# A mixture of experts: sixteen experts with 64 token slots, sixteen with 32, placed on the chip by their number of tokens

### What is the reference?

```python
D_MODEL, SEQ, N_GROUPS, EXPERTS_PER_GROUP, TOP_K_IN_GROUP, D_EXPERT = 1024, 256, 4, 8, 2, 256

def hierarchical_moe(u, w_group_router, b_group_router, w_expert_router, b_expert_router, w_gate, w_up, w_down):
    ...
    g_val, g_idx = lax.top_k(g_probs, 1)
    ...
    e_val, e_idx = lax.top_k(in_probs, TOP_K_IN_GROUP)
    e_val = e_val / jnp.sum(e_val, axis=-1, keepdims=True)
    weights = g_val * e_val
    expert_id = g_idx * EXPERTS_PER_GROUP + e_idx
    combine = jnp.einsum("tk,tke->te", weights, jax.nn.one_hot(expert_id, N_EXPERTS, dtype=jnp.float32)).astype(t.dtype)
    out = jnp.zeros_like(t)
    for e in range(N_EXPERTS):
        hid = jax.nn.silu(t @ w_gate[e].astype(t.dtype)) * (t @ w_up[e].astype(t.dtype))
        out = out + combine[:, e:e + 1] * (hid @ w_down[e].astype(t.dtype))
    return out.reshape(bsz, s, d)

def reference(x, ...):
    h = x
    for l in range(DEPTH):
        h = h + token_mixer(rms_norm(h, g_mix[l]), ...)
        h = h + hierarchical_moe(rms_norm(h, g_ffn[l]), ...)
    return rms_norm(h, g_final)
```

### What was edited?

The experts of the mixture get places. The first six experts keep places 0 to 5 (FIXED); the others are put in order of their number of tokens by a comparison of all pairs on VectorE and four small products on TensorE, which also carry the token ranks over to the places. Places 0 to 15 have 64 slots, places 16 to 31 have 32. The wide places run as before, in four groups of two blocks; the narrow ones in two groups of two blocks, four experts side by side in each block, 32 columns each. SyncE reads the expert of each place from SBUF (`order_e`) before it issues that place's loads. A second round is run if an expert has over 64 tokens or if more than WIDE - FIXED = 10 of the others have over 32. The extra place holds unit 8 and not unit 20. The token ranks are spread over the slots by products with the whole rank matrix and no longer by way of `rank_q`.

```diff
-NQ = NE // QUAD
...
-SPAN = 4
-SPAN_UNITS = SPAN * UNITS
-EXTRA = 20
+EXTRA = 8
+PAIRS = NE // 2
+SPAN_UNITS = PAIRS // 2 * 3
+
+
+WIDE = NE // 2
+WIDE_GROUPS, GROUPS = WIDE // QUAD, WIDE // QUAD + (NE - WIDE) // (2 * QUAD)
+WIDE_BLOCKS, BLOCKS = 2 * WIDE_GROUPS, 2 * GROUPS
+
+FIXED = 6
+SECOND = 512.0
...
+        def block_experts(b):
+            return (2 * b, 2) if b < WIDE_BLOCKS else (WIDE + 4 * (b - WIDE_BLOCKS), 4)
+
+        def pairs_done(b):
+
+
+            return b if b < WIDE_BLOCKS else WIDE_BLOCKS + 2 * (b - WIDE_BLOCKS)
...
-            def load_unit(g, n, quarters=range(4)):
-
-                pair, part = n % UNITS // 3, n % 3
+            def load_unit(n, quarters=range(4), experts=None):
+
+                part = n % 3
+                experts = experts or (n // 3 * 2, n // 3 * 2 + 1)
                 dst, full = (extra[:, :, :], extra_full) if n == EXTRA else (unit(n % RING), ex_full[n % RING])
                 for quarter in quarters:
                     j, h = quarter // 2, quarter % 2
-                    e = g % NQ * QUAD + (2 * pair + j)
+                    e = experts[j]
...
+                if n == EXTRA + RING:
                     return
                 before = n - (SPAN_UNITS if n == EXTRA else RING)
-                g, pair, part = first + before // UNITS, before % UNITS // 3, before % 3
+                pair, part = first * (PAIRS // 2) + before // 3, before % 3
                 if part < 2:
-                    sp.wait_ge((pe_gu_half, pe_gu)[part], g * 2 + (pair + 1))
+                    sp.wait_ge((pe_gu_half, pe_gu)[part], pair + 1)
                 else:
-                    sp.wait_ge(pe_down, g * 2 + (pair + 2))
+                    sp.wait_ge(pe_down, pair + 2)
+
+            def placed(at):
+                return nc.values_load(order_e[0:1, bass.ds(at, 1)], engines=[ENG.SP], min_val=0, max_val=NE - 1)
...
+            load_unit(EXTRA)
+
+            sp.wait_ge(dve_order, 1)
             for n in range(RING, SPAN_UNITS):
                 if n != EXTRA:
+                    experts = [placed(n // 3 * 2 + j) for j in range(2)]
                     place_free(0, n)
-                    load_unit(n // UNITS, n)
+                    load_unit(n, experts=experts)
...
+            with loop(ENG.SP, 1, n_rounds * 2) as i:
                 for n in range(SPAN_UNITS):
-                    place_free(i * SPAN, n)
-                    load_unit(i * SPAN + n // UNITS, n)
+                    experts = [placed(i % 2 * (NE // 2) + (n // 3 * 2 + j)) for j in range(2)]
+                    place_free(i, n)
+                    load_unit(n, experts=experts)
...
-            link(gp.memset(pair_row[:, :, :], 0.0))
-            link(gp.affine_select(out=pair_row[:, :, :].rearrange("q a (b s) -> q (a b) s", b=2),
-                                  in_=pair_row[:, :, :].rearrange("q a (b s) -> q (a b) s", b=2),
-                                  compare_op=ALU.not_equal, fill=1.0, base=0,
-                                  pattern=[[-1, QUAD], [0, SLOTS]], channel_multiplier=1))
+            link(gp.memset(block_row[:, :, :], 0.0))
+            for first, step, width in ((0, 2, SLOTS), (WIDE_BLOCKS, 4, SLOTS // 2)):
+                last = WIDE_BLOCKS if first == 0 else BLOCKS
+                rows = block_row[:, first:last, :].rearrange("q b (h s) -> q b h s", s=width)
+                link(gp.affine_select(out=rows, in_=rows, compare_op=ALU.not_equal, fill=1.0,
+                                      base=0 if first == 0 else -WIDE,
+                                      pattern=[[-step, last - first], [-1, step], [0, width]], channel_multiplier=1))
+
+
+            link(gp.iota(place_k[:, 0:1], pattern=[[0, 1]], base=0, channel_multiplier=1,
+                         allow_small_or_imprecise_dtypes=True))
+            link(gp.memset(place_k[:, 1:2], -1.0))
+            link(gp.affine_select(out=place_k[:, 1:2], in_=place_k[:, 1:2], compare_op=ALU.is_ge, fill=0.0,
+                                  base=-FIXED, pattern=[[0, 1]], channel_multiplier=1))
+            link(gp.iota(place_k[:, 2:3], pattern=[[0, 1]], base=NE, channel_multiplier=-1,
+                         allow_small_or_imprecise_dtypes=True))
+            gp.affine_select(out=place_k[:, 2:3], in_=place_k[:, 2:3], compare_op=ALU.is_ge, fill=float(NE - FIXED),
+                             base=FIXED, pattern=[[0, 1]], channel_multiplier=-1).then_inc(gp_place, 1)
...
                                                    scalar=1.0, in1=mask[:, tc, :], op0=ALU.add, op1=ALU.mult))
             v.wait_ge(dve_step, last)
-            v.tensor_scalar(rank[:, :, NE:], rank[:, :, 0:QUAD], -float(SLOTS), None, ALU.add
-                            ).then_inc(dve_rank, 1)
-            def fill_sel(q):
+            v.scalar_tensor_tensor(out=rt[:, 11, :, :], in0=rt[:, 8, :, :], scalar=SECOND, in1=rt[:, 9, :, :],
+                                   op0=ALU.mult, op1=ALU.add).then_inc(dve_rank, 1)
+
+
+            counts = ps[:, 6, 2 * NE:3 * NE]
+            link(v.scalar_tensor_tensor(out=place[:, 0, :], in0=counts[0:NE, :], scalar=float(NE), in1=desc[0:NE, :],
+                                        op0=ALU.mult, op1=ALU.add))
+            link(v.tensor_tensor(place[:, 1, :], place[:, 0, :], ident[0:NE, 0:NE], ALU.mult))
+            link(v.tensor_reduce(place_c[:, 0:1], place[:, 1, :], AX, ALU.add))
+            link(v.tensor_scalar(place[:, 1, FIXED:], place[:, 0, FIXED:], place_c[:, 0:1], None, ALU.is_gt))
+            link(v.tensor_reduce(place_c[:, 1:2], place[:, 1, FIXED:], AX, ALU.add))
+            link(v.tensor_scalar(place_c[:, 2:3], place_c[:, 1:2], place_k[:, 1:2], place_k[:, 2:3], ALU.mult, ALU.add))
+            v.tensor_scalar(place[:, 2, :], desc[0:NE, :], place_c[:, 2:3], None, ALU.is_equal).then_inc(dve_place, 1)
+
+            def fill_sel(u, ranks):
+                wide = u < WIDE_GROUPS
+                first, n = (QUAD * u, QUAD) if wide else (WIDE + 2 * QUAD * (u - WIDE_GROUPS), 2 * QUAD)
                 for tc in range(TC):
                     ins = v.tensor_tensor(
-                        sel[:, tc, :].rearrange("p (e s) -> p e s", s=SLOTS),
-                        bcast(rank[:, tc, q].rearrange("p (e a) -> p e a", a=1), 2, SLOTS),
-                        bcast(iota_s[:, :].rearrange("p (a s) -> p a s", a=1), 1, QUAD), ALU.is_equal)
+                        sel[:, tc, :].rearrange("p (e s) -> p e s", e=n),
+                        bcast(ranks[:, tc, first:first + n].rearrange("p (e a) -> p e a", a=1), 2, 2 * P // n),
+                        bcast(iota_s[:, 0:2 * P // n].rearrange("p (a s) -> p a s", a=1), 1, n), ALU.is_equal)
                 return ins
 
-            v.wait_ge(dve_rank, 1)
-            fill_sel(slice(0, QUAD)).then_inc(dve_sel, 1)
-
-            link(v.tensor_reduce(stat[:, 12:13], ps[:, 6, 2 * NE:3 * NE], AX, ALU.max))
-            link(v.tensor_scalar(stat[:, 13:14], stat[:, 12:13], float(SLOTS), 1.0, ALU.is_gt, ALU.add))
+            fill_sel(0, rt[:, 9, :, :]).then_inc(dve_sel, 1)
+            v.wait_ge(pe_rankT, 1)
+            v.tensor_copy(rankT0[:, :], ps[0:NE, 7, 0:T]).then_inc(dve_rankT0, 1)
+
+
+
+            link(v.tensor_reduce(stat[:, 12:13], counts, AX, ALU.max))
+            link(v.tensor_scalar(rt[:, 6, 0, FIXED:], counts[:, FIXED:], float(SLOTS // 2), None, ALU.is_gt))
+            link(v.tensor_reduce(stat[:, 13:14], rt[:, 6, 0, FIXED:], AX, ALU.add))
+            link(v.tensor_scalar(stat[:, 13:14], stat[:, 13:14], float(WIDE - FIXED), None, ALU.is_gt))
+            link(v.scalar_tensor_tensor(out=stat[:, 13:14], in0=stat[:, 12:13], scalar=float(SLOTS),
+                                        in1=stat[:, 13:14], op0=ALU.is_gt, op1=ALU.max))
+            link(v.tensor_scalar(stat[:, 13:14], stat[:, 13:14], 1.0, None, ALU.add))
             for k in range(2, T // SLOTS):
                 link(v.scalar_tensor_tensor(out=stat[:, 13:14], in0=stat[:, 12:13], scalar=float(k * SLOTS),
                                             in1=stat[:, 13:14], op0=ALU.is_gt, op1=ALU.add))
             v.tensor_copy(rounds[:, :], stat[:, 13:14]).then_inc(rounds_ready, 1)
...
+            v.wait_ge(pe_place, 1)
+            v.tensor_copy(order_e[:, :], ps[0:1, 7, T:T + NE]).then_inc(dve_order, 1)
+            ranks2 = ps[:, 7, T + NE:T + 3 * NE].rearrange("p (t e) -> p t e", t=TC)
+            v.tensor_scalar(secondT[:, :], ps[0:NE, 7, 0:T], SECOND - 0.5, -SECOND, ALU.is_gt, ALU.mult).then_inc(dve_step, 1)
+            n[0] += 1
+            link(v.tensor_scalar(rt[:, 11, :, :], ranks2, SECOND - 0.5, None, ALU.is_gt))
+            link(v.scalar_tensor_tensor(out=rank[:, :, 0:NE], in0=rt[:, 11, :, :], scalar=-SECOND, in1=ranks2,
+                                        op0=ALU.mult, op1=ALU.add))
+            v.tensor_tensor(rankT[:, :], secondT[:, :], ps[0:NE, 7, 0:T], ALU.add).then_inc(dve_rankT, 1)
+            step(v.tensor_scalar(rank[:, :, NE:], rank[:, :, 0:QUAD], -float(SLOTS), None, ALU.add))
```

(157 more changed lines are left out.)

55 lines of the change are left out of this document (25 added, 30 removed).

### What did one profiled run look like?

How to read it: one execution, slowest core, us unless ns; L and a number is a source line. 1 busy time by engine, 2 the same in 40 slices (tenths; PEclk the granted TensorE clock), 3 DMA queues, 4 the chain that set the end, 5 groups by cost and what they waited for, 6 DMA issues and landing times.

```text
span 511.8 us, 8136 instructions
## 1 busy us (share of the span) xinstructions
PE 494.0 (97%) x3151; PEld 352.5 (69%) x3151; DVE 245.4 (48%) x524; ACT 228.4 (45%) x327; POOL 145.2 (28%) x78
## 2 busy tenths in 40 slices
PE   7999999989999999999989999999999999999993
PEld 6899999979998999999753534535353353535431
DVE  3679999998697037874732111121212211121223
ACT  5745566569785576452441411314132231412314
POOL 3669788872685860061000000000000000000000
PEclk8999999989999999999999999999999999999998
DMA  8686888542743658589879999899999999999002
GB/s 297 210 248 209 278 285 291 174 164 64 198 166 112 206 191 289 190 303 356 298 275 371 413 409 409 338 331 411 407 410 410 408 410 410 410 409 367 0 0 82
DMA packets 70870, 143.37 MB, mean 280 GB/s; under 512 B 6253, under 2 KB 45197, under 8 KB 70842
## 3 DMA queue, kind: packets, MB, share of 16 engines
q1 hardware_dynamic: 70840, 142.98, 76.1%
q10 hardware_dynamic: 2, 0.00, 0.0%
HBM read 141.91 MB, written 1.05 MB: 279 GB/s over the span
## 4 chain that ended last, share of the span: by engine, by line
PE 87%; DVE 3%; DMA 3%; ACT 3%; SPq 3%; issue 1%; DVEq 0%
PE ps L1342 22%; PE ps L1138 12%; PE ps L1140 12%; PE ps L1139 12%; PE ps L1379 11%; PE ps L1294 6%; PE ps L1325 6%; SPq L367 1%; PE ps L1176 1%; PE ps L1189 1%; DMA gffn<-in_g_ffn 1%; SPq L370 1%; DVE hg L914 1%; DMA ring<-in_w_in 1%; DMA bufB<-in_conf_ln_b 1%; PE ps L1352 1%
## 5 line engine op out<-in xcount | busy, mean ns | idle before, releaser
L466 POOL TENSOR_TENSOR ring_r<-ring,ring_r 128x1024 fp32r<-128x1024 f32 x58 | 140.3, 2446 | 85.4 <-ACT ring_r L513 85.4
L1138 PE MATMUL ps<-u_hi,ring_r 128*128 128x256 f32 x368 | 104.6, 284 | 1.2 <-ACT gateA L521 0.6
L1140 PE MATMUL ps<-u_hi,ring_r 128*128 128x256 f32 x368 | 104.2, 283 | 0.0
L1139 PE MATMUL ps<-u_lo,ring_r 128*128 128x256 f32 x368 | 104.2, 283 | 0.0
L825 DVE SCALAR_TENSOR_TENSOR ps<-cpad,par,ps 128x256 f32<-128x256 f32 x232 | 92.0, 479 | 1.1 <-ACT ps L540 1.1
L1342 PE MATMUL ps<-ring,xslot 128*64 128x512 f32 x384 | 85.1, 594 | 0.0
L513 ACT ACTIVATE ring_r<-ring 128x2048 fp32r<-128x2048 f32 x35 | 66.8, 1909 | 18.0 <-DMA ring<-in_w_rnn_out 8.0
L1138 PEld LDWEIGHTS ps<-u_hi,ring_r 128*128 128x128 f32 x368 | 70.6, 192 | 1.8 <-POOL ring_r L466 0.9
L1033 DVE SCALAR_TENSOR_TENSOR y_lo<-ps,wslot,y_hi 128x1024 fp32r<-128x1024 f32 x16 | 20.5, 1284 | 105.5 <-ACT y_hi L698 105.5
L1139 PEld LDWEIGHTS ps<-u_lo,ring_r 128*128 128x128 f32 x368 | 70.6, 192 | 0.0
L1140 PEld LDWEIGHTS ps<-u_hi,ring_r 128*128 128x128 f32 x368 | 70.6, 192 | 0.0
(11 more groups left out here) (226 smaller groups left out, 768.6 us busy)
## 6 DMA issues: line engine op xcount, KB each, us to landing
ring<-in_w_in SPq DMA_DIRECT2D x24, 1024.0 KB, 5.6
ring<-in_w_gate SPq DMA_DIRECT2D x48, 512.0 KB, 8.1
ring<-in_w_up SPq DMA_DIRECT2D x48, 512.0 KB, 9.0
ring<-in_w_down SPq DMA_DIRECT2D x40, 512.0 KB, 8.2
ring_high<-in_w_gate SPq DMA_DIRECT2D x16, 512.0 KB, 7.8
ring_high<-in_w_up SPq DMA_DIRECT2D x16, 512.0 KB, 8.7
ring_high<-in_w_down SPq DMA_DIRECT2D x16, 512.0 KB, 8.0
ring<-in_w_rnn_out SPq DMA_DIRECT2D x4, 1024.0 KB, 5.0
```

What stands on the lines that cost most here:

```text
L466: gp.tensor_tensor(ring_r[:, MIX_SLOT + k % SEG, cols], ring[:, MIX_SLOT + k % SEG, cols], ring_r[:, HI_SLOT + k % SEG, cols].bitcast(F32) ...
L1138: pe.matmul(dst, w_hi(k), x_hi(k), start=(k == 0), stop=False)
L1139: pe.matmul(dst, w_hi(k), x_lo(k), start=False, stop=False)
L1140: last = pe.matmul(dst, w_lo(k), x_hi(k), start=False, stop=(k == KC - 1))
```

### What were the times without the change?

| | before |
|---|---|
| times of three executions | 514.04, 514.54 and 994.12 us (median 514.54) |
| the profiled execution | 513.87 us, span 511.8 us |
| PE busy | 494.0 us (97%) |
| VectorE, ACT, GpSimd busy | 245.4, 228.4, 145.2 us |
| DMA | 143.37 MB, mean 280 GB/s |
| the chain that ended last | PE 87% of the span |
| of it gate-up / down products of the experts | 22% / 11% |

### What happened to the run time?

Change in run time: -3.6%.

| | before | after |
|---|---|---|
| median of the undisturbed executions | 514.09 us (514.04 to 514.54) | 495.75 us (494.05 to 496.5) |
| ratio, 95% interval | | 0.964 (0.961 to 0.967) |
| the profiled execution | 513.87 us, span 511.8 us | 496.5 us, span 494.7 us |
| PE busy | 494.0 us (97%) | 439.3 us (89%) |
| DMA | mean 280 GB/s | mean 290 GB/s |

The time fell by 18.3 us; 488 us had been forecast, in a range of 481 to 498. One execution of the kernel before, of 994.12 us, is left out as disturbed. First the page after: TensorE's row by slices, its granted clock, the DMA row, the rate, and the chain by engine and line.

The account below looks back on a forecast made before the run. The prediction took the weights to bind: 39 units at 409 GB/s land at about 472 us, the last block ends near 477, a 10.2 us tail gives 487, and 1 us for GpSimd's setup 488 us; range 481 to 498.

Parts of the forecast that it names:

- A second round: Strongest rival: over ten of 26 freely placed experts above 32 tokens; adds 246 us, about 734 us; called unlikely, slower 0.05.
- the case without fourfold overlap: Narrow groups: four of 32 columns overlap no better than two, 2 x 51.6 us; TensorE ends at 485, time 496 us.
- A narrow group costs as much as a wide one, since four instructions of 32 columns overlap: Mixture on TensorE: a narrow group again takes 30.5 us if the overlap is twice as good; TensorE then needs 183 us.
- The last weights land at about 472 us: Mixture's late loads: 39 units, 81.8 MB, 200 us at 409 GB/s, the last landing at about 472 us.
- 268.3 + 3: Start of late loads: first pair's gate-up ended at 268.3 us before; some 3 us later from small operations in VectorE's routing chain.
- Five microseconds from the last landing to the last product: Mixture's end: after landing at about 472, second half of gate-up, scatter, transposes and down end near 477 us.
- last block: Term from the last landing, about 472 us, to the end of the last block's remaining work, near 477 us.
- 1 us allowed for GpSimd's added setup: Last term of the sum: 1 us for GpSimd's added setup, from 487 to 488 us.
- tail: After the mixture's last products: 10.2 us to the kernel's end, as before the change, giving 487 us.

### Why was the forecast right, and where it was off?

The forecast was that with two of the eight groups' gathers and scatters gone the weights, and no longer TensorE, set the end: 488 us, range 481 to 498; measured 495.75 us, a fall of 18.3 us. The mechanism held; the sum was 8 us short. For the case without fourfold overlap the forecast had 496 us. That this is the measured time is chance: the overlap held.

**The main cause, shown.** Before, TensorE set the end of the mixture, 244.4 us without a gap; with the weights that are loaded during the mixture cut to half their bytes the kernel before still took 514.95 us. The change takes a quarter of the groups out of TensorE's work, and then the weights set the end. The changed kernel's mixture lasts 224.65 us on TensorE (259.54 to 484.19 us), in which it waits 33 us for weights that arrive at 409 GB/s. With half their bytes the changed kernel took 478.17 us, and with half their bytes, full packets and no reads of the places on SyncE 468.14 us. So the gain is the part of TensorE's work that lay above the transfers, and no more.

**"A narrow group costs as much as a wide one, since four instructions of 32 columns overlap" was right, and hardly mattered.** 64 instructions took 7.00 us where 32 wide ones take 7.02 us. With the gate-up products of two experts run ahead of those of the other two, TensorE was busy 24 us longer, and the kernel took 498.16 us, 2.4 us more: 18 us of that work went into time in which TensorE had waited for weights (14.7 us of waits were left of 33.1). So most of what this overlap saves ends as idle time. What the 18.3 us come from is then, as an estimate, mainly gathering and scattering six times rather than eight: a wide group of 30.5 us holds 9.5 us beside its gate-up and down products, which makes 19 us for two groups; with no more than two abreast, TensorE would end at 259.5 + 4 x 30.5 + 2 x 51.6 = 484.7 us, and the weights let it end at 484.2. No run took the overlap from the down products as well. The Trainium skill, TensorEngine Tiling (Array Packing), section Theoretical Speedup, puts a small dimension of at most 32 at up to 4x against 2x for 64; the trace agrees for these products (109 ns an instruction against 219).

**"The last weights land at about 472 us" was 6.6 us early.** This is the term that was too small. The first load after the preloaded ones went out at 271.2 us, as forecast (268.3 + 3), though by luck: the routing chain became 3.8 us longer and not 3, and the router's logits were done 1.5 us earlier. But the sum then took 409 GB/s from the first moment to the last byte. In the first stretch a load can go only when TensorE frees a place, and between 271 and 290 us the rate was 162, 269, 341, 317 and 397 GB/s: 5.9 MB where 7.8 would have gone, 4.6 us. At the end the transfers ran out slowly (84 GB/s from 476 to 478 us), and the last one, issued at 462.1 us, took 16.5 us to land, at 478.6 us: some 3 us after full speed would have ended them. That the first stretch counts in full is read from the trace; the run that started the loads earlier lost as much in another place and fell by 1.5 us at most. The Trainium skill, DMA: Bandwidth & Descriptors, section Where 436 GB/s comes from, says that about 358 GB/s from memory binds such loads; here one core held 408 to 410 GB/s for 180 us, so the measurement decides.

**"Five microseconds from the last landing to the last product" held: 5.5.** The last block did not wait for that landing. It started at 468.6 us with its first weights; those of the second half of its gate-up landed at 473.6 us (issued at 458.2 us, 15.5 us to land), and from there the rest took 10.6 us. TensorE had stood idle for 15 us when the first weights came, its granted clock was at 0.50, the 1.2 GHz level, and 0.62 on average from 468 to 474 us. The gate-up took 8.97 us there and 7.00 us in the first narrow block. Such a start at the lower level followed each of the three waits. The Trainium skill, TensorE: Matmul & The Clock Gate, section What's actually happening, names the same two levels, idle and busy; the trace agrees. The lower clock cost little here: with the second weights at 473.6 us and half a gate-up at 3.5 us, the gate-up could not have ended before 477.1 us at the full clock, and it ended at 477.6 us (an estimate from these rows).

**Span and time.** The forecast added up the profile's span and gave the sum as the time. The profiled execution was 2.1 us longer than its span before (513.87 and 511.8) and 1.8 us after. Against that, 1 us allowed for GpSimd's added setup did not appear. Landing 6.6, last block 0.5, tail 0.3, time over span 1.8, less 1: 8.2 us, against 8.5 us between the forecast and the profiled execution (496.5).

**The rivals.** A second round did not run: the page shows 143.49 MB moved, as before. SyncE's reads of the expert of each place, 3.1 to 3.6 us a unit with the issue from 400 to 410 us, stay under the 5.1 us of the unit's transfer; without them the kernel took 494.57 us, the same within the intervals.

**Left open.** Why the router's logits came 1.5 us earlier. The mixer's products were shorter (median 280 ns after, 283 ns before; their three lines were busy for 310.7 and 313.0 us), which is of that size, but why was not tried.

### What carries over to other kernels?

When an engine and the transfers are both full, cut the bytes alone and see whether the time moves: a DMA share of 1.0 didn't mean that the transfers set the end. The gain of a faster engine stops at the next bound, so add up that bound with its own start and end, here the first releases of the ring and the last transfers. TensorE started at its lower clock after each wait for weights; what that costs depends on when its next data come, and here they came so late that it cost under 1 us at the end, as estimated above. Before more overlap is built, ask which part of the saving lies above that bound; here fewer gathers alone would, by the estimate above, have given almost all of it, and under the bytes lay the ring's order of release.

### What did the runs show of the hardware that was not expected?

- Four float32 instructions of 128x512 with 32 columns each run side by side in the time of two with 64 (64 in 7.00 us, 32 in 7.02 us), and their weight loads of 110 ns, four to a round, did not lengthen it. They need not stand next to each other in the program: with four down products of one pair of experts ahead of four of the other, 32 instructions still took 3.65 us, while 32 gate-up instructions of one pair ahead of the other's cost most of the overlap (12.18 us for 64).
- Halving the size of every packet cost rate: 304 GB/s at a DMA share of 0.94, where full packets give 409 GB/s at 1.03.
- TensorE's clock fell to its lower level during each wait for weights, and the first instructions after it took up to 1063 ns for 592.
